# A mixture-of-experts plan with two quads fewer per layer, and split weight loads in its overflow loop

### Which function is being tuned?

```
D_MODEL, N_EXPERTS, TOP_K, D_EXPERT, D_SHARED = 1024, 64, 8, 256, 256

def moe_tokens(h, rw, rb, w1, w3, w2, s1, s3, s2):
    s = jax.nn.sigmoid(h.astype(jnp.float32) @ rw.astype(jnp.float32))
    _, idx = lax.top_k(s + rb.astype(jnp.float32), TOP_K)
    g = jnp.take_along_axis(s, idx, axis=-1)
    g = g / jnp.sum(g, axis=-1, keepdims=True) * ROUTE_SCALE
    routed = moe_dispatch(h, idx, g, w1, w3, w2)   # per expert: (silu(x @ w1[e]) * (x @ w3[e])) @ w2[e], times g, summed by row
    shared = (jax.nn.silu(h @ s1) * (h @ s3)) @ s2
    return (routed + shared).astype(h.dtype)
```

### What was edited?

`SIZES` is another list: it adds up to 180 units instead of 188, and since the last place (4 units in both) is not laid out, a layer has 44 quads instead of 46. Sorted by size, the ranks 1, 2, 4 and 8 lose a unit each (8 to 7, 7 to 6, 6 to 5, 5 to 4), ranks 34 and 35 go from three to two, rank 58 from two to one, and the last place goes from the sixteenth to the fifteenth rank while the sixteenth gets three units. The order of the places along the list differs too. `NOV`, the largest number of loop rounds that is provided for, goes from 36 to 39. In the counted loop the loads of w1 and w3 wait for a new semaphore that ScalarE raises when the lift is done; the load of w2 still waits for the end of the lowering, but that signal is given before VectorE's copy of the result and no longer behind it. TensorE waits for w2 only ahead of the lowering.

```diff
-SIZES = [1, 2, 5, 3, 3, 2, 3, 4, 2, 2, 5, 2, 2, 3, 5, 2, 2, 2, 2, 7, 2, 3, 3, 3, 2, 4, 2, 3, 3, 4, 2, 6,
-         4, 1, 3, 2, 2, 3, 1, 8, 1, 3, 3, 4, 2, 3, 1, 3, 6, 3, 2, 2, 5, 2, 4, 3, 2, 2, 3, 4, 3, 2, 1, 4]
+SIZES = [2, 2, 1, 3, 3, 5, 1, 4, 2, 2, 3, 3, 5, 3, 3, 2, 3, 2, 1, 4, 6, 2, 2, 3, 1, 1, 3, 7, 1, 2, 3, 2,
+         3, 3, 5, 2, 4, 4, 2, 2, 2, 2, 3, 3, 2, 6, 2, 3, 2, 2, 3, 2, 4, 3, 3, 2, 5, 2, 4, 4, 1, 2, 2, 4]
...
-NOV = 36
+NOV = 39
...
+        x_up_free, x_down_in = g.sem("x_up_free"), g.sem("x_down_in")
...
                 sp.wait_ge(lowered, LAST_Q[LAST - SLOTS] + 1)
+                sp.sem_inc(x_up_free, 1)
                 sp.sem_inc(x_free, 1)
                 with sp.Fori(0, m) as o:
                     e = sp.value_load(g.bexp[0:1, bass.ds(o + NE, 1)], min_val=0, max_val=NE - 1)
+                    sp.wait_ge(x_up_free, o + 1)
+                    load_up(g, l, sp, XS, e, x_in)
                     sp.wait_ge(x_free, o + 1)
-                    load_up(g, l, sp, XS, e, x_in)
-                    load_down(g, l, sp, XS, e, x_in)
+                    load_down(g, l, sp, XS, e, x_down_in)
...
                 with pe.Fori(0, m) as o:
-                    pe.wait_ge(x_in, 48 * o + 48)
+                    pe.wait_ge(x_in, 32 * o + 32)
                     pe.wait_ge(x_hgt, o + 1)
                     lift_rows([XS] * 4, x_lifted)
                     pe.wait_ge(x_hid, o + 1)
                     turn_hidden(x_turned_hid)
                     pe.wait_ge(x_hidt, o + 1)
+                    pe.wait_ge(x_down_in, 16 * o + 16)
                     lower_rows([XS] * 4, (x_half, x_lowered))
...
                     act.wait_ge(x_lifted, o + 1)
+                    act.sem_inc(x_up_free, 1)
...
                     dve.wait_ge(x_lowered, o + 1)
+                    dve.sem_inc(x_free, 1)
                     dve.tensor_copy(by_column(y[0], 1), by_row(flat(Y[1]))).then_inc(x_dve, 1)
-                    dve.sem_inc(x_free, 1)
```

### What did one profiled run look like?

One profiled execution on the slowest core, in us unless ns is written; L12 is line 12 of the kernel. 1 busy time (PEld: TensorE's weight loads), 2 busy tenths in 40 slices (PEclk: granted clock), 3 DMA queues, 4 the chain that ended last, 5 costly groups with the idle time before them and its releaser, 6 DMA issues. The chain is left out here.

```text
span 2504.7 us, 39972 instructions
## 1 busy us (share of the span) xinstructions
PE 2263.1 (90%) x16389; PEld 1226.1 (49%) x16389; DVE 732.6 (29%) x1674; ACT 479.6 (19%) x1036; POOL 224.5 (9%) x267
## 2 busy tenths in 40 slices
PE   6999599897899999999977989879799999999986
PEld 4874255595533333333364766559543333333336
DVE  3452367513311111111154212451521111111116
ACT  2120244303211111111102212110321111111111
POOL 0000100001111111111100000000111111111110
PEclk8999698898999999999988999879899999999998
DMA  7210575502799999999772320030589999999957
GB/s 269 106 45 24 187 270 205 205 13 92 319 409 382 415 407 399 391 394 398 299 291 69 68 51 18 0 101 1 216 315 402 416 406 420 373 389 401 394 202 298
DMA packets 163683, 629.68 MB, mean 251 GB/s; under 512 B 45312, under 2 KB 55328, under 8 KB 113836
## 3 DMA queue, kind: packets, MB, share of 16 engines
q1 hardware_dynamic: 133868, 548.81, 56.8%
q0 software_dynamic: 28384, 76.08, 7.9%
q10 hardware_dynamic: 1248, 2.23, 0.2%
HBM read 593.40 MB, written 62.87 MB: 262 GB/s over the span
## 5 line engine op out<-in xcount | busy, mean ns | idle before, releaser
L1482 PE MATMUL ps<-early_slots,hgT 128*32 128x512 f32 x3328 | 462.8, 602 | 26.1 <-issue 22.2
L1482 PE MATMUL ps<-late_slots,hgT 128*32 128x512 f32 x2688 | 421.9, 603 | 12.5 <-issue 10.0
L1482 PEld LDWEIGHTS ps<-early_slots,hgT 128*32 128x32 f32 x3328 | 127.8, 111 | 252.7 <-issue 246.4
L1498 PE MATMUL ps<-early_slots,hidT 128*32 128x512 f32 x1664 | 232.7, 595 | 1.8 <-DVE y L1617 1.8
L1610 DVE SCALAR_TENSOR_TENSOR hidq<-ps,gate,silu 128x256 f32<-128x256 f32 x94 | 45.5, 484 | 589.8 <-ACT silu L1574 581.2
L1498 PE MATMUL ps<-late_slots,hidT 128*32 128x512 f32 x1344 | 210.7, 595 | 1.0 <-DVE hidT L1642 1.0
L1482 PEld LDWEIGHTS ps<-late_slots,hgT 128*32 128x32 f32 x2688 | 111.7, 111 | 197.7 <-issue 189.0
L1574 ACT ACTIVATE silu<-ps 128x256 f32<-128x256 f32 x92 | 35.2, 383 | 827.3 <-PE ps L1482 827.3
L1339 POOL DMA_INDIRECT hg<-h_rows,from_row x92 | 93.2, 1013 | 936.6 <-DVE gate L1605 881.4
L1617 DVE COPY y<-ps 128x512 f32<-128x512 f32 x92 | 63.7, 692 | 338.8 <-PE ps L1498 338.8
L416 PE MATMUL ps<-hT,ring 128*128 128x272 f32 x512 | 122.9, 399 | 10.1 <-ACT hT L322 10.1
(11 more groups left out here) (367 smaller groups left out, 2584.0 us busy)
## 6 DMA issues: line engine op xcount, KB each, us to landing
early_slots<-in_exp_w_dram SPq DMA_DIRECT2D x234, 1024.0 KB, 14.7
late_slots<-in_exp_w_dram SPq DMA_DIRECT2D x150, 1024.0 KB, 15.2
modw<-in_w_mod_dram SPq DMA_DIRECT2D x40, 1024.0 KB, 5.2
early_slots<-y_pairs SPq DMA_DIRECT2D x20, 1024.0 KB, 18.2
ring<-in_ab_w_in_dram SPq DMA_DIRECT2D x6, 2048.0 KB, 9.0
late_slots<-y_pairs SPq DMA_DIRECT2D x12, 1024.0 KB, 18.7
slab<-in_w_mod_dram SPq DMA_DIRECT2D x4, 2048.0 KB, 19.9
ring<-in_c_w_in_dram SPq DMA_DIRECT2D x4, 2048.0 KB, 11.1
```

The source lines that it names most:

```text
L1482: last = pe.matmul(flat(UP)[UNIT * j:UNIT * j + UNIT, :].rearrange("p (a n) -> p a n", a=2), hgT[:, k, UNIT * j:UNIT * j + UNIT], w13[slot ...
L1498: last = pe.matmul(flat(Y[half])[UNIT * j:UNIT * j + UNIT, :], hidT[:, k, UNIT * j:UNIT * j + UNIT], w2[slots[j]][:, k, half * 512:half * ...
```

### How fast was the old version?

| what | value |
|---|---|
| median of three runs | 2511.34 us (2505.77 to 2515.99) |
| the profiled execution's own time | 2506.45 us |
| its span in the profile | 2504.7 us |
| TensorE matmul busy | 2263.1 us, 90% of the span |
| VectorE / ScalarE / GpSimd busy | 29% / 19% / 9% |
| mean granted TensorE clock | 0.943 |
| HBM read / written | 593.40 MB / 62.87 MB |

### Did it help?

The edit cost 0.97% of the run time.

The changed kernel takes 2531.93 us (median; 2526.36 to 2539.23) against 2508.56 us for the kernel before: a ratio of 1.0097, 95% interval 1.0061 to 1.0134. It is slower by about 1%, where a gain of 0.5% had been forecast.

What follows compares the result with a forecast made beforehand. The prediction took TensorE to bound both expert stages, with weight traffic close behind. Removed quads at -32 us and an added loop round at +20 us gave -12 us, about 2499 us, range 2462 to 2560.

Steps and rivals of the forecast that it cites:

- TensorE sets the pace, so a removed quad is worth up to 12.03 us: Both expert stages: quads follow every 12.03 us with hardly a gap; four fewer quads free 48 us of TensorE time.
- Of 594 us at a DMA share of 0.96, some 24 us can be won: Layer 1's expert stage: about 570 us are transfers, leaving at most 24 us; expected gain 10 to 20 us per layer.
- The waits of the lift without a visible releaser are late weights: Lifts in both layers: 32.2 us of waits with no visible releaser were read as weights arriving late.
- One added round, at about 20 us: Counted loop: one more round over both layers was likeliest, none or two nearly as likely; a round estimated at 20 us.
- The split waits gain little: Counted loop: separate waits for the weight loads were expected to gain little at so few rounds; no size given.
- The other side, +56 us by four rounds and half of the quads' gain lost: Both layers: four added rounds and DMA swallowing half the gain, -24 + 80 = +56, 2567 us; slower overall given 0.32.

### Why was the forecast wrong?

**The cause.** The change loses because two more loop rounds run in layer 1 and the fixed quads that were removed give almost nothing back. From the first to the last round's lift layer 1 takes 32.2 us more; the quad stages became 1.1 and 1.2 us shorter. That sums to +30 us; the medians differ by 23 us, with an interval of 15 to 34 us. Held to one round per layer, which leaves out the rows of the second and third round, the changed kernel took 2501.64 us against 2504.96 us before: a ratio of 0.9972 (0.9936 to 1.0007).

**TensorE sets the pace, so a removed quad is worth up to 12.03 us.** This was the failing step. The quads did follow each other every 12.03 us where nothing was late, but the DMA engines set the length of the stage. Both plans move the same weights: 63 experts of 3 MB per layer less those loaded early, whatever the number of quads. In both the DMA share is 0.97 and the rate 392 GB/s, for 581.6 us and 580.5 us; in the middle of layer 1's stage the share is 0.99. Removing work from TensorE left TensorE waiting. With half of w2 not loaded from the sixth place on, in the new plan and in the old, the two quads that a layer lost became worth 15.8 us in layer 0 and 17.6 us in layer 1. The Trainium skill, in "HBM Reference", section "Specifications (TRN2)", gives about 425 GB/s for a core that streams alone; the trace agrees as far as it goes: the best 24 us windows of layer 1's stage show 422 GB/s before and 421 GB/s after, at a full share.

**Of 594 us at a DMA share of 0.96, some 24 us can be won.** The forecast hedged with this sum and took 10 to 20 us per layer. Its window, 1830 to 2424 us, took in 5 us ahead of the quads and 8 us of the loop, where the share is 0.29 and 0.07; over the quad stage alone it is 0.97. What is missing there is not free for the taking either: 0.97 of 581 us and 0.99 of the middle 456 us leave about 13 of 17 idle us for the stage's two ends, so the middle at 0.99 was the number to read. Over the six quad stages of the three kernels that kept the new order and full weights (changed, held to one round, with the old loop) the mean is 579.2 us, so that against the kernel before (581.6 us in its one profile) 2.5 us per layer were won, not 10 to 20.

**The waits of the lift without a visible releaser are late weights.** Right: over both layers they grew from 32.2 to 59.7 us when TensorE got less to do per byte, and with half of w2 left out they came to 11.8 us in the new plan and 0.2 us in the old. A longer one also slows what follows: in the changed kernel the lifts behind waits of 4 to 6 us took 8.8 to 9.9 us instead of 7.0, the granted clock of the 24 us windows around the slowest three being 0.86 of 2.4 GHz, so that TensorE ran part of them at 1.2 GHz, the lower of its two levels. The Trainium skill, "TensorE: Matmul & The Clock Gate", section "Why this matters for your kernels", advises against idle gaps in TensorE for this reason, and the trace agrees, by the 9.43 us of the lift behind a wait of 4.93 us; here the gaps came with the plan.

**The order of the sizes.** The new list also changed the order, to which the forecast gave no price. The same sizes in one other order gave stages of 576.6 and 585.2 us, on average the same, and 2535.5 us, so nothing points to the order as the cause; other orders were not run.

**One added round, at about 20 us.** The count was a guess that the trace before could not decide: it was two, both in layer 1. The price was closer: the two added rounds took 15.3 and 16.9 us, of which TensorE's own chain is about 14. It was too high because it let the loads of w1 and w3 land in up to 14.7 us, which is the median of loads in the quad stage, at a DMA share of 0.97; in the loop, at a DMA share of 0.49, they landed within 8.0 us. With one added round the sum of the measured terms would still have been no gain: -2 + 16 us.

**The split waits gain little.** True for one round per layer, where no load of a further round can start early. With three rounds they save 17.4 us: the new sizes with the old loop took 2555.94 us, a ratio of 1.0182 (1.0124 to 1.0241) to the kernel before.

**The other side, +56 us by four rounds and half of the quads' gain lost.** Its mechanism was the right one, with the sizes apportioned wrongly: two rounds were added and not four, and nearly all of the quads' gain was lost and not half.

### What carries over to other kernels?

Where an engine is 96% busy and the DMA engines are too, take the DMA share over the stage's middle alone: at 0.99, as here in both plans, it says that cutting the engine's work buys waiting. Price a fixed unit of work by what it adds to the binding resource, here bytes: a removed quad took almost none with it, while each loop round that was added is a chain of about 14 us on TensorE that nothing else fills, and reloads 3 MB, which cost nearly nothing more with the split waits and about 9 us or more with the old ones. And count the rounds for the inputs that are measured before trading fixed work for counted work.

### What did the runs show of the hardware that was not expected?

- Short waits can cost TensorE more than their length. In the timeline of layer 0's quad stage the waits ahead of the lifts come to 29.6 us in the changed kernel, and the lifts behind them are longer by 13.9 us in sum; in the kernel before it is 14.8 and 7.4 us. One lift behind a wait of 1.87 us took 8.71 us; another, in layer 1, took 7.07 us behind 3.20 us.
- The queue of the indirect transfers moved 76.08 MB in either kernel, though four quads' gathers and scatters are gone and only two rounds' came: padding rows, which the bounds check skips, cost no bytes that show there. Only the packets of that queue fell, from 28,384 to 27,808.
